# Moving the value heads' short convolution from VectorE to GpSimd in a hybrid delta-rule and attention kernel

## The diff under test

The value heads' convolution goes to GpSimd. [...] Two buffers for the sums take turns. VectorE keeps the query and key tiles, and the inverse root. On ScalarE the SiLU of a value tile now comes one head later than before: that of head h - 1 stands behind the query and key tiles of head h, and that of the last head behind the root.

```diff
--- before.py
+++ after.py
@@ -2376,6 +2376,8 @@
     Q, K, V = range(3)
     with stage(nc) as st:
         conv = [st.sb(f"conv{s}", [P, SEQ]) for s in range(3)]
+        conv_v = st.sb("conv_v", [P, SEQ])
+        shifted = st.sb("shifted_v", [P, SEQ])
         sq, diag = ([st.sb(f"{n}{s}", [P, SEQ]) for s in range(2)] for n in ("sq", "diag"))
         results = q_T, k_T, v_T
         taps = st.sb("taps", [P, CONV_K, 3 * DN_HEADS])
@@ -2384,6 +2386,7 @@
         ir = InverseRoot(st, nc, const, NT, 1.0, diag, groups=2 * DN_HEADS)
         small_in, convolved, silu_done, squared, tap_done = (st.sem(n) for n in ("small_in", "convolved", "silu_done", "squared", "tap_done"))
         gate_a, gate_v = st.sem("gate_a"), st.sem("gate_v")
+        v_sums, v_scaled, v_added, v_silu = [conv[V], conv_v], st.sem("v_scaled"), st.sem("v_added"), st.sem("v_silu")
         with nc.Block() as block:
             @block.tensor
             def _(pe):
@@ -2394,6 +2397,22 @@
                 for g in range(2 * DN_HEADS):
                     ir.pe_spread(pe, g)
 
+            @block.gpsimd
+            def _(pool):
+                pool.wait_ge(small_in, 48)
+                for h in range(DN_HEADS):
+                    tap = lambda back, n: taps[:, CONV_K - 1 - back, DN_HEADS * V + h:DN_HEADS * V + h + 1].to_broadcast([P, n])
+                    src, sums, before = raw[V][:, h, :], v_sums[h % 2], (CONV_K - 1) * h
+                    wait(pool, v_silu, h - 1)
+                    nc.gpsimd.tensor_tensor(sums[:, :], src, tap(0, SEQ), ALU.mult).then_inc(v_added, 1)
+                    for back in range(1, CONV_K):
+                        n = SEQ - back
+                        wait(pool, v_added, CONV_K * h + back if back > 1 else CONV_K * h)
+                        nc.gpsimd.tensor_tensor(shifted[:, 0:n], src[:, 0:n], tap(back, n), ALU.mult).then_inc(v_scaled, 1)
+                        pool.wait_ge(v_scaled, before + back)
+                        pool.wait_ge(v_added, CONV_K * h + back)
+                        nc.gpsimd.tensor_tensor(sums[:, back:], sums[:, back:], shifted[:, 0:n], ALU.add).then_inc(v_added, 1)
+
             @block.scalar
             def _(act):
                 for dst, src in ((taps[:, :, :], "conv_w"), (a_log[:, :], "a_log"), (dt_bias[:, :], "dt_bias")):
@@ -2408,14 +2427,18 @@
                 own(nc.scalar.activation(t1[:, :, :], t1[:, :, :], ACT.Ln, bias=const["c_ones"][:, 0:1]))
                 own(nc.scalar.activation(a_log[:, :], a_log[:, :], ACT.Exp))
                 for h in range(DN_HEADS):
-                    for b in (Q, K, V):
-                        act.wait_ge(convolved, 3 * h + b + 1)
+                    for b in (Q, K):
+                        act.wait_ge(convolved, 2 * h + b + 1)
                         nc.scalar.activation(results[b][:, h, :], conv[b][:, :], ACT.Silu).then_inc(silu_done, 1)
-                        if b < V:
-                            act.wait_ge(silu_done, 3 * h + b + 1)
-                            wait(act, ir.summed, 2 * h + b - 1)
-                            nc.scalar.activation(sq[b][:, :], results[b][:, h, :], ACT.Square).then_inc(squared, 1)
+                        act.wait_ge(silu_done, 2 * h + b + 1)
+                        wait(act, ir.summed, 2 * h + b - 1)
+                        nc.scalar.activation(sq[b][:, :], results[b][:, h, :], ACT.Square).then_inc(squared, 1)
+                    if h > 0:
+                        act.wait_ge(v_added, CONV_K * h)
+                        nc.scalar.activation(results[V][:, h - 1, :], v_sums[(h - 1) % 2][:, :], ACT.Silu).then_inc(v_silu, 1)
                 ir.act_root(act)
+                act.wait_ge(v_added, CONV_K * DN_HEADS)
+                nc.scalar.activation(results[V][:, DN_HEADS - 1, :], v_sums[(DN_HEADS - 1) % 2][:, :], ACT.Silu).then_inc(v_silu, 1)
 
             @block.vector
             def _(dve):
@@ -2423,11 +2446,11 @@
                 dve.wait_ge(small_in, 48)
                 own(nc.vector.tensor_tensor(t0[:, :, :], db_da[:, :, DN_HEADS:], dt_bias[:, :].unsqueeze(1).to_broadcast([P, NT, DN_HEADS]), ALU.add))
                 for h in peeled(dve, DN_HEADS):
-                    for b in (Q, K, V):
+                    for b in (Q, K):
                         tap = lambda back: taps[:, CONV_K - 1 - back, ds(DN_HEADS * b + h, 1)]
                         src, sums = raw[b][:, h, :], conv[b]
-                        wait(dve, silu_done, 3 * h + b - 2)
-                        n = 3 * (3 * h + b)
+                        wait(dve, silu_done, 2 * h + b - 1)
+                        n = 3 * (2 * h + b)
                         nc.vector.tensor_scalar(sums[:, :], src, tap(0), None, ALU.mult).then_inc(tap_done, 1)
                         for back in range(1, CONV_K):
                             dve.wait_ge(tap_done, n + back)
@@ -2440,7 +2463,7 @@
                 own(nc.vector.tensor_tensor(t0[:, :, :], t0[:, :, :], t1[:, :, :], ALU.add))
                 own(nc.vector.tensor_tensor(t0[:, :, :], t0[:, :, :], a_log[:, :].unsqueeze(1).to_broadcast([P, NT, DN_HEADS]), ALU.mult))
                 own(nc.vector.tensor_scalar(decay[:, :, :], t0[:, :, :], -1.0, None, ALU.mult))
-                dve.wait_ge(silu_done, 3 * DN_HEADS)
+                dve.wait_ge(silu_done, 2 * DN_HEADS)
                 ir.dve_invert(dve)
                 ir.dve_diag(dve, 0)
                 for g in range(2 * DN_HEADS):
```

## The computation

```python
def causal_depthwise_conv(x, w):
    width = w.shape[0]
    return lax.conv_general_dilated(
        x, w[:, None, :].astype(x.dtype), window_strides=(1,), padding=[(width - 1, 0)],
        dimension_numbers=('NWC', 'WIO', 'NWC'), feature_group_count=x.shape[-1])
...
        qkv = jax.nn.silu(causal_depthwise_conv(jnp.concatenate([dq, dk, dv], axis=-1), conv_w[l]))
        dq, dk, dv = jnp.split(qkv, [DN_QK_W, 2 * DN_QK_W], axis=-1)
        q = l2norm(dq.reshape(b, s, DN_HEADS, DN_DK)) * (DN_DK ** -0.5)
        k = l2norm(dk.reshape(b, s, DN_HEADS, DN_DK))
        v = dv.reshape(b, s, DN_HEADS, DN_DV)
        beta = jax.nn.sigmoid(db.astype(f32))
        g = -jnp.exp(a_log[l].astype(f32)) * jax.nn.softplus(da.astype(f32) + dt_bias[l].astype(f32))
        o_dn = gated_delta_rule_chunked(q, k, v, beta, g).astype(x.dtype)
```

## Baseline

| | before |
|---|---|
| time, median of 3 | 3987.91 us (3986.92 to 3989.48) |
| the profiled execution | 3990.4 us |
| its span | 3988.6 us |
| TensorE busy | 3426.6 us (86%) |
| VectorE busy | 1971.1 us (49%) |
| ScalarE busy | 1164.3 us (29%) |
| GpSimd busy | 1069.7 us (27%) |
| mean granted TensorE clock | 0.93 of full |
| the convolution of the twelve tiles | 712.45 to 770.87 us of the span |
| first work of the next stage | 797.66 us of the span |

### Profiler output for the unedited kernel

The page is one execution under the profiler, slowest core; times in us unless marked ns, Lnnn a source line. Parts: engine busy times, 40 slices in busy tenths (PEclk is TensorE's granted clock), DMA queues, the critical chain, the costliest instruction groups (busy, mean ns, idle before and its releaser), DMA issues. The chain is left out here.

```text
span 3988.6 us, 47794 instructions
## 1 busy us (share of the span) xinstructions
PE 3426.6 (86%) x18452; PEld 2666.4 (67%) x18452; DVE 1971.1 (49%) x3235; ACT 1164.3 (29%) x2105; POOL 1069.7 (27%) x570
## 2 busy tenths in 40 slices
PE   5697899589778987999999939899797898998978
PEld 4366666389667866787878827676565676765657
DVE  3599677756525444545453562233455322334553
ACT  3354455323212222000000021233354112333540
POOL 2123000054225524444343303211101332111012
PEclk7799999689889998999999969999899899998998
DMA  3011100000112112313131111110001211100011
GB/s 106 27 33 32 29 5 1 1 8 1 64 32 75 53 37 87 104 58 100 58 100 58 47 63 29 43 28 11 15 2 69 69 38 43 28 12 15 3 69 64
DMA packets 228788, 171.07 MB, mean 43 GB/s; under 512 B 42224, under 2 KB 215840, under 8 KB 227840
## 3 DMA queue, kind: packets, MB, share of 16 engines
q1 hardware_dynamic: 226016, 167.81, 13.8%
q10 hardware_dynamic: 2592, 0.81, 0.1%
HBM read 151.66 MB, written 16.93 MB: 42 GB/s over the span
## 5 line engine op out<-in xcount | busy, mean ns | idle before, releaser
L1441 DVE TENSOR_TENSOR I-15501S<-I-15501S,c_causal 128x256 f32<-128x256 f32 x64 | 27.7, 432 | 458.5 <-PE I-15501S L1379 458.5
L771 DVE TENSOR_TENSOR I-13066act_f<-I-13065act_g,I-13072p_u 128x512 f32<-128x512 f32 x44 | 28.3, 684 | 258.1 <-PE I-13072p_u L265 258.1
L757 ACT ACTIVATE I-13065act_g<-I-13071p_g 128x1024 f32<-128x1024 f32 x22 | 22.6, 1028 | 422.1 <-PE I-13071p_g L265 422.1
L871 DVE SCALAR_TENSOR_TENSOR y_T<-y_T 128x1024 f32<-128x1024 f32 x48 | 139.7, 2962 | 5.8 <-DMA y_T<-in_w_ada 5.8
L261 PE MATMUL I-13071p_g<-hf_hi,I-13047w_hi 128*128 128x512 f32 x352 | 109.4, 392 | 5.0 <-POOL hf_lo L480 5.0
L263 PE MATMUL I-13071p_g<-hf_lo,I-13047w_hi 128*128 128x512 f32 x352 | 109.2, 392 | 0.0
L265 PE MATMUL I-13071p_g<-hf_hi,I-13049w_lo 128*128 128x512 f32 x352 | 109.2, 392 | 0.0
L265 PE MATMUL I-13072p_u<-hf_hi,I-13050w_lo 128*128 128x512 f32 x352 | 108.4, 389 | 0.0
L261 PE MATMUL I-13072p_u<-hf_hi,I-13048w_hi 128*128 128x512 f32 x352 | 108.4, 389 | 0.0
L263 PE MATMUL I-13072p_u<-hf_lo,I-13048w_hi 128*128 128x512 f32 x352 | 108.4, 389 | 0.0
L1321 POOL TENSOR_TENSOR I-15491w_hi<-I-15489w_raw,c_ones 128x1024 fp32r<-128x1024 f32 x16 | 30.3, 1894 | 269.3 <-PE I-15505half L1332 189.9
(11 more groups left out here) (1149 smaller groups left out, 10254.5 us busy)
## 6 DMA issues: line engine op xcount, KB each, us to landing
y_T<-in_w_ada SPq DMA_DIRECT2D x48, 512.0 KB, 3.5
saved_x<-x_T SPq DMA_DIRECT2D x3, 4096.0 KB, 13.6
x_T<-saved_x SPq DMA_DIRECT2D x3, 4096.0 KB, 15.1
I-13045w_raw<-in_w_gate SPq DMA_DIRECT2D x22, 512.0 KB, 4.6
I-13046w_raw<-in_w_up SPq DMA_DIRECT2D x22, 512.0 KB, 4.0
I-15489w_raw<-in_w_in SPq DMA_DIRECT2D x16, 512.0 KB
I-15490w_raw<-in_w_in SPq DMA_DIRECT2D x14, 512.0 KB, 3.9
I-13059d_raw<-in_w_down SPq DMA_DIRECT2D x11, 512.0 KB, 4.7
```

The costliest lines, as they stand in the source:

```text
L771: nc.vector.tensor_tensor(act_f[:, cols], act_g[:, cols], p_u[:, h, :], ALU.mult).then_inc(product, 1)
L871: self.nc.vector.scalar_tensor_tensor(out=self.raw[s], in0=self.raw[s], scalar=1.0, in1=self.c_row, op0=ALU.mult, op1=ALU.mult, accum_out= ...
```

## Timing with the edit

Slower: a run takes 0.71% more time than it did.

| | before | after |
|---|---|---|
| time, median | 3988.69 us (3986.92 to 3991.95, 4 runs) | 4017.86 us (4012.5 to 4021.32, 4 runs) |
| the profiled execution | 3990.4 us | 4012.5 us |
| the stage, its first VectorE operation to the first work behind its barrier | 712.22 to 797.66, 85.4 us | 710.33 to 823.16, 112.8 us |
| GpSimd busy, whole span | 1069.7 us | 1144.4 us |
| VectorE busy, whole span | 1971.1 us | 1995.5 us |

The kernel is slower: the ratio after to before is 1.0071, 95% interval 1.0055 to 1.0087, that is 22 to 35 us. The stage alone is 27.4 us longer. The profiled execution was the fastest of the four after, and outside the stage it took 5.3 us less than the one before (3897.9 against 3903.2 us), so its span grew by only 22.1 us; why the rest of the program was that much shorter was not looked into.

What follows compares the result with a forecast made beforehand. VectorE bounds the delta-rule preparation; taking turns with GpSimd, its convolutions end at 798 us, and 6 us of key-tile work puts the root at 804.5 against 773.4, 31 us later: 4019 us, between 4003 and 4031.

Steps and rivals of the forecast that it cites:

- VectorE's convolution sets the stage: Delta-rule preparation: VectorE convolves twelve tiles back to back, 4.95 us each, then the inverse root; four tiles less frees 19.8 us.
- the engines alternate: Delta-rule preparation: VectorE and GpSimd take turns, each VectorE pass waiting for a GpSimd pass and lengthening the next.
- one pass of VectorE adds 0.90 us to a GpSimd pass: Value-tile convolution: GpSimd passes grow by 0.90 us per VectorE pass, half that for its plain multiply; 0.8 us used.
- 20.2 us for a value tile on GpSimd: Value-tile convolution: 14.6 us alone plus 7 x 0.8 us of turns; four tiles take 81 us, from 712 to 793 us.
- the add was taken at the 2.36 us: GpSimd's value-tile cost alone: three passes over two tiles at 2.36 us each, beside four multiplies at 1.89 us.
- 5 us behind GpSimd at the end: End of the convolutions: VectorE gets about 28 of 32 passes through by 793 us; its last four end at 798 us.
- convolutions ending 85.6 us into the stage: Delta-rule preparation: VectorE's last convolution passes end at 798 us, the stage's work having begun at 712 us.
- the root 31 us later than before: Inverse root: starts at about 804.5 us against 773.4, after the last key tile's 6 us; the stage behind moves equally.
- The other side that was named: Delta-rule preparation: engines hardly hold each other up, 12 us are gained, 3976 us; chance of faster 0.08.

## Looking back

### Why the prediction was right, and which of its terms were off

The main cause: VectorE and GpSimd take turns at SBUF, one pass each, and the passes moved to GpSimd were done in the middle of VectorE's own. GpSimd's 28 passes, seven for each of four value tiles, made VectorE's eight tiles, 39.6 us of work alone, take 81.7 us. With VectorE's running sums in PSUM and nothing else changed, the same eight tiles beside the same 28 passes took 43.5 us, and the kernel 3986.4 us where the one before took 3992.6 beside it, a ratio of 0.9987, against 1.0071 for the changed kernel. With the older taps' multiplies left out, 16 GpSimd passes, the eight tiles took 65.7 us; with only the first multiply of each value tile left, four passes, 45.1 us.

Point by point:

1. Forecast: VectorE's convolution sets the stage, and the stage's length goes straight into the time. So it was, within the scatter: the stage grew by 27.4 us in the profiled execution and the median by 29 (interval 22 to 35), while the span of the profiled execution grew by 22.1, as the rest of the program was 5.3 us shorter in it.
2. Forecast: the engines alternate, as a row of the feed-forward stage before the change had shown, where a pass of VectorE ended 1.08 us after the pass of GpSimd within which it began. In the changed stage it ended 1.08 us after it as well. VectorE's multiply-and-add passes took 2.4 to 2.85 us in the mean of a group in place of 1.28, and GpSimd's adds 2.85 in place of 2.0. The Trainium skill, page "SBUF — State Buffer", section "Who interferes with whom", says that the two engines contend only for a port pair that they share, which is an exclusive lock: an instruction of VectorE with two SBUF inputs contends with one of GpSimd that reads SBUF, and one with at most one SBUF input, outside the modes that use both ports, does not. The traces agree on both sides: 2.85 us with the sums in SBUF, 1.29 us with the sums in PSUM. The exclusion was not complete in time: a pair of passes that take 1.89 and 1.28 us alone took 2.83 us, not 3.17.
3. Forecast: one pass of VectorE adds 0.90 us to a GpSimd pass, the plain multiply, which is shorter (0.75 us alone), about half of that. Measured: 0.86 us (2.75 against 1.89, 2.85 against 1.99), and after a plain multiply 0.33 us (2.22 against 1.89). VectorE's plain multiply itself waited as the others did: 2.4 us in place of 0.75.
4. Forecast: 20.2 us for a value tile on GpSimd, 81 us for four. Measured: 18.5, 19.4, 18.6 and 20.0 us, 76.5 in all, and 7.1 us in which GpSimd waited for a buffer. The tile was somewhat over-sized: the add was taken at the 2.36 us of a subtraction of two tiles elsewhere in the kernel; alone it measured 1.99 us, and 2.35 only for the first of the three. GpSimd ended 83.6 us into the stage, 2.6 us more than forecast: the wait more than made up for what the tiles fell short, and that the two errors were of opposite sign is luck.
5. Not forecast: that wait of 7.1 us. GpSimd's third tile needs the buffer of the first, whose SiLU ScalarE takes only behind the second head's key tile (754.24 us); GpSimd had been ready at 748.2. Nothing in the trace shows it to have cost VectorE's path time, as VectorE ran alone and at its own pace meanwhile: in 7.1 us it makes some five passes, where turns of 2.83 us give it two or three. By this count VectorE was not 5 us behind GpSimd at the end, as forecast, but 2 us ahead (792.0 against 793.9 us).
6. Forecast: convolutions ending 85.6 us into the stage, the root 31 us later than before. Measured: 81.7 us, and 26.9 us later. Points 4 and 5 are the difference. The stage thus grew by 3.7 us less than the 31 us forecast, and the medians by 1.8 us more than the stage; that the median came within about 1 us of the 4019 us forecast is partly luck.
7. The other side that was named, that the engines hardly hold each other up and the root comes 12 us earlier, did not happen. With only the first multiply of each value tile left on GpSimd, four turns in place of 28, the stage was 9.3 us shorter than in the kernel before, and the kernel took 3979.3 us against 3992.6: a gain of about that size is there when the turns are nearly gone.

Where the gain went, then: four value tiles left VectorE's path (-19.1 us, 58.7 before less the 39.6 of eight tiles), 28 turns came onto it (+42 us, 1.5 us each), and so did the longer tail of a key tile behind the last convolution (+4.4 us). The sum is the stage's 27.4 us.

### What to carry to other kernels

Before moving work from a busy VectorE to an idle GpSimd, don't ask only how long GpSimd takes, but how many passes it makes while VectorE works in SBUF on the path: here each cost VectorE 1.5 us, and the kernel got slower even though it took a third of VectorE's tiles away. A row of the old trace in which both are busy tells the price: look for a VectorE pass that ends just behind a GpSimd pass. If VectorE's second operand can lie in PSUM, as here the running sums did, the two run side by side; then see that GpSimd is done before VectorE's chain of small operations begins, as most of those wait for the pass in progress too, up to 2.2 us each.

### What the runs showed of the hardware that was not expected

- The turns hold for tiny operations with their operands in SBUF: with 32 or 64 elements a partition and 0.17 to 0.22 us alone, five in the two kernels took 1.92 to 2.22 us beside GpSimd passes of 1.89 to 2.85 us, and three that came in the middle of a pass took 0.95 to 1.43 us. In the kernel with the sums in PSUM that is what made the end phase 6 us longer. Not all of them waited: one took 0.19 us at 761.38 us, between two passes, and two reciprocals, with one operand each, took 0.35 and 0.55 us within a pass, as in the kernel before.
- VectorE's products of one SBUF and one PSUM operand into SBUF ran within a GpSimd pass at their own speed in the kernel before (two of 128x512 in 1.28 us).
- VectorE's plain multiply took 1.28 us into PSUM and 0.75 us into SBUF; the pass of multiply and add 1.29 and 1.28 us.
- GpSimd's add with its result one element (4 bytes) into the row took 2.35 us, at two or three elements 1.99 us. Why was not tried.
